# Rotary scores of two page groups as 64-row products on both row halves

## What was changed

The rotary product leaves the `score` step and becomes a step of its own, `rope`, after the scores of every odd group. It serves two groups, that is two banks, with four products of 64 rows and 256 columns: the upper row half holds a group's first two pages and the lower its last two. First the upper half works for the even group's bank and the lower for the odd group's; then, when the last of these has ended, the other way round. VectorE spreads the turned rotary keys to 256 columns instead of 512, into four buffers instead of two, and takes the maxima of both groups after the pair. The copies of a turned latent wait for the end of the latent products alone.

```diff
+    cols["even4"] = (i[:, None] // 32) % 2 == np.arange(2)[None, :]
...
-        RTB = [halves[0][:, 0:512], SMALL[:, 1024:1536]]
+        RTB = [halves[0][:, 256 * i:256 * i + 256] for i in range(2)] + [SMALL[:, 1024 + 256 * i:1280 + 256 * i] for i in range(2)]
...
                 yield "score", n
+                if g % 2:
+                    yield "rope", n
...
                     for ct in range(2):
                         pe.wait_ge(*at("c_turned_a" if ct == 0 else "c_turned", (n, ct)))
-                        mm(pe, ps, QLS[:, ct, b, :], cT[:, ct * 512:ct * 512 + 512], ct == 0, False)
-                    pe.wait_ge(*at("c_turned", (n, 2)))
-                    mm(pe, ps, QRS[:, b, :], RTB[n % 2], False, True).then_inc(*to("score_done", (b, g)))
+                        ins = mm(pe, ps, QLS[:, ct, b, :], cT[:, ct * 512:ct * 512 + 512], ct == 0, False)
+                    ins.then_inc(*to("latent_done", (b, g)))
+                elif kind == "rope":
+                    b, g = divmod(n, 4)
+                    for i in range(2):
+                        for x in range(2):
+                            m = n - 1 + (i + x) % 2
+                            rows, cols = slice(64 * x, 64 * x + 64), slice(256 * x, 256 * x + 256)
+                            pe.wait_ge(*at("c_turned", (m, 2)) if i == 0 else at("rope_half", (b, g, 1)))
+                            ins = mm(pe, of(("score",) + divmod(m, 4))[:, cols], QRS[rows, b, :], RTB[m % 4][rows, :], False, i == 1)
+                            ins.then_inc(*(to("score_done", (b, g)) if i else to("rope_half", (b, g, x))))
...
                     if n >= 2:
-                        act.wait_ge(*at("score_done", divmod(n - 2, 4)))
+                        act.wait_ge(*at("latent_done", divmod(n - 2, 4)))
...
                     if n >= 2:
-                        dve.wait_ge(*at("score_done", divmod(n - 2, 4)))
+                        dve.wait_ge(*at("latent_done", divmod(n - 2, 4)))
...
-                    dve.tensor_tensor(RTB[n % 2].rearrange("p (j t) -> p j t", j=4),
-                                      of(("turn", n, 2))[:, 0:P].unsqueeze(1).broadcast_to([P, 4, P]),
-                                      mla_const("group4").unsqueeze(2).broadcast_to([P, 4, P]), ALU.mult)\
+                    if n >= 4:
+                        dve.wait_ge(*at("score_done", ((n - 4) // 4, (n - 4) % 4 | 1)))
+                    dve.tensor_tensor(RTB[n % 4].rearrange("p (j t) -> p j t", j=2),
+                                      of(("turn", n, 2))[:, 0:P].unsqueeze(1).broadcast_to([P, 2, P]),
+                                      mla_const("even4").unsqueeze(2).broadcast_to([P, 2, P]), ALU.mult)\
                        .then_inc(*to("c_turned", (n, 2)))
-                elif kind == "score":
-                    b, g = divmod(n, 4)
-                    dve.wait_ge(*at("score_done", (b, g)))
-                    if b and g == 0:
+                elif kind == "rope":
+                    b, last = divmod(n, 4)
+                    dve.wait_ge(*at("score_done", (b, last)))
+                    if b and last == 1:
                         dve.wait_ge(*at("s_maxr", b - 1))
-                    dve.tensor_reduce(SMX[:, g:g + 1], of(("score", b, g)), AX.X, ALU.max).then_inc(*to("s_gmax", (b, g)))
+                    for g in (last - 1, last):
+                        dve.tensor_reduce(SMX[:, g:g + 1], of(("score", b, g)), AX.X, ALU.max).then_inc(*to("s_gmax", (b, g)))
```

More of the change, by code:

```diff
@@ L87, in constants @@
         for k, v in cols.items():
-            if (k in ("swap", "spread", "group4", "causal", "causal8", "cos", "sin")) == mla:
+            if (k in ("swap", "spread", "group4", "even4", "causal", "causal8", "cos", "sin")) == mla:
                 v = np.asarray(v, np.float32)
@@ L126 @@
     "prompt_attention_products": "ps_done pt_done po_done ot_done",
-    "sample_attention_products": "turn_done score_done sp_done s_values ol_done",
+    "sample_attention_products": "turn_done latent_done rope_half score_done sp_done s_values ol_done",
     "norm_rstd": "rstd_ln rstd",
@@ L3093, in pe_mla @@
             for kind, n in mla_order():
-                b, g = divmod(n, 4) if kind in ("turn", "score") else (n, 0)
+                b, g = divmod(n, 4) if kind in ("turn", "score", "rope") else (n, 0)
                 cT = CTB[n % 2]
```

## What the kernel has to compute

```python
def mla_attend_sample(q_lat, q_rope, c, kr, pages_c, pages_kr, page_table):
    c_past = pages_c[page_table].reshape(B, -1, C).astype(c.dtype)
    kr_past = pages_kr[page_table].reshape(B, -1, MLA_ROPE).astype(kr.dtype)
    s_past = jnp.einsum('bqhc,bkc->bhqk', q_lat, c_past) + jnp.einsum('bqhr,bkr->bhqk', q_rope, kr_past)
    s_new = jnp.einsum('bqhc,bkc->bhqk', q_lat, c) + jnp.einsum('bqhr,bkr->bhqk', q_rope, kr)
    ...
    s = jnp.concatenate([s_past.astype(jnp.float32), s_new], axis=-1) * MLA_SCALE
    pr = jax.nn.softmax(s, axis=-1).astype(c.dtype)
    return jnp.einsum('bhqk,bkc->bqhc', pr[..., :P], c_past) + jnp.einsum('bhqk,bkc->bqhc', pr[..., P:], c)
```

## The kernel as it stood

| what | value |
|---|---|
| median of 3 runs | 2973.45 us (2968.43 to 2973.81) |
| the profiled execution, its own time | 2973.65 us |
| span of the profiled execution | 2972.0 us |
| granted clock of TensorE, mean | 0.97 |
| TensorE busy | 2805.1 us (94%) |
| VectorE busy | 1486.1 us (50%) |
| ScalarE busy | 1069.7 us (36%) |

### Profiler output for the unedited kernel

One profiled execution on the slowest core, in us unless ns is written; L12 is line 12 of the kernel. 1 busy time (PEld: TensorE's weight loads), 2 busy tenths in 40 slices (PEclk: granted clock), 3 DMA queues, 4 the chain that ended last, 5 costly groups with the idle time before them and its releaser, 6 DMA issues.

```text
span 2972.0 us, 58833 instructions
## 1 busy us (share of the span) xinstructions
PE 2805.1 (94%) x22823; PEld 2229.6 (75%) x22823; DVE 1486.1 (50%) x3081; ACT 1069.7 (36%) x3237; POOL 563.1 (19%) x703
## 2 busy tenths in 40 slices
PE   7999989999988899999999899999998999999998
PEld 4778758897765567898766778768896679857888
DVE  7554447632343317662642454317645874446761
ACT  2234334422432214431655444224422134324431
POOL 0013110063222200044100221110061003210044
PEclk9999999999999999999999997699999999999999
DMA  5420124344222313443433003434441430123442
GB/s 153 157 64 6 43 65 142 128 137 114 70 79 80 106 58 119 136 132 108 141 102 105 6 15 113 128 104 141 130 137 58 134 114 5 24 54 127 131 127 82
DMA packets 356657, 287.84 MB, mean 97 GB/s; under 512 B 74700, under 2 KB 352764, under 8 KB 355996
## 3 DMA queue, kind: packets, MB, share of 16 engines
q1 hardware_dynamic: 337456, 267.03, 29.3%
q10 hardware_dynamic: 14828, 14.93, 1.5%
q0 software_dynamic: 4096, 2.11, 0.4%
HBM read 263.29 MB, written 20.73 MB: 96 GB/s over the span
## 4 chain that ended last, share of the span: by engine, by line
PE 86%; DVE 6%; issue 2%; ACT 2%; SPq 1%; DMA 1%; POOL 1%; ACTq 0%; POOLq 0%; DVEq 0%
PE bank L358 84%; SPq L2929 1%; DMA arena<-cache_mla_latent 1%; PE bank L3103 1%; POOL arena L1627 1%; PE bank L3126 0%; DVE h L1966 0%; DVE post_scaled L471 0%; DVE x L474 0%; PE bank L1579 0%; DVE small L1398 0%; DVE arena L1514 0%; DVE arena L1516 0%; DVE h L1965 0%; DVE h L453 0%
## 5 line engine op out<-in xcount | busy, mean ns | idle before, releaser
L358 PE MATMUL bank<-h,weights 128*128 128x320 f32 (+2 forms) x3152 | 796.0, 411 | 17.8 <-ACT h L440 17.8
L358 PEld LDWEIGHTS bank<-h,weights 128*128 128x128 f32 (+1 forms) x3152 | 572.1, 190 | 230.1 <-issue 32.1
L358 PE MATMUL bank<-arena,weights 128*128 128x320 f32 (+5 forms) x3088 | 672.5, 378 | 14.8 <-DVE arena L1516 6.8
L358 PE MATMUL bank<-arena 128*128 128x160 f32 (+7 forms) x5074 | 663.2, 294 | 9.7 <-DVE arena L2728 5.1
L358 PEld LDWEIGHTS bank<-arena,weights 128*128 128x128 f32 (+2 forms) x3088 | 508.7, 189 | 161.8 <-issue 27.5
L358 PEld LDWEIGHTS bank<-arena 128*128 128x128 f32 (+2 forms) x5074 | 566.3, 176 | 35.9 <-issue 10.8
L1627 POOL TENSOR_TENSOR arena<-arena,consts 128x256 f32<-128x256 f32 x162 | 118.8, 738 | 765.9 <-DVE arena L1954 450.2
L551 POOL TENSOR_TENSOR arena<-weights 128x512 f32<-128x512 f32 (+1 forms) x48 | 59.1, 1231 | 727.3 <-DMA weights<-ffn_w_down 632.0
L358 PE MATMUL bank<-h,arena 64*64 64x64 f32 (+3 forms) x2944 | 165.4, 229 | 12.2 <-POOL arena L1627 10.4
L358 PEld LDWEIGHTS bank<-h,arena 64*64 64x64 f32 (+1 forms) x2944 | 143.0, 141 | 18.0 <-POOL arena L1627 14.1
L874 DVE SCALAR_TENSOR_TENSOR arena<-arena,params 128x336 f32<-128x336 f32 x176 | 108.0, 614 | 65.8 <-ACT arena L734 56.9
(11 more groups left out here) (366 smaller groups left out, 3756.5 us busy)
## 6 DMA issues: line engine op xcount, KB each, us to landing
weights<-ffn_w_up SPq DMA_DIRECT2D x88, 1024.0 KB, 5.1
weights<-ffn_w_down SPq DMA_DIRECT2D x32, 1024.0 KB, 5.4
weights<-rw_wrkv SPq DMA_DIRECT2D x24, 1024.0 KB, 5.3
weights<-gdn_w_in SPq DMA_DIRECT2D x24, 1024.0 KB, 5.4
arena<-cache_mla_latent SPq DMA_DIRECT2D x128, 128.0 KB, 2.3
weights<-ffn_w_down SPq DMA_DIRECT2D x16, 768.0 KB, 5.0
weights<-rw_wo SPq DMA_DIRECT2D x8, 1024.0 KB, 5.3
weights<-gdn_wo SPq DMA_DIRECT2D x8, 1024.0 KB, 5.7
```

The costliest lines, as they stand in the source:

```text
L358: return pe.matmul(out, lhsT, rhs, start=first, stop=last, skip_group_check=True)
```

## Expected

The prediction took work behind TensorE's wait for the next sample's pages to count: 9.2 us in six samples plus 1.3 us in the first and last, +10.5 us on 2973.45 us, so 2984 us, range 2976 to 2991.

## Measured

Run time stayed within half a per cent, up by 0.31%.

The changed kernel takes 2981.1 us (median of 20 runs) against 2971.86 us before: 1.0031 times as long, 95% interval 1.002 to 1.0041, so 9.2 us slower. The forecast was 2984 us, 10.5 us above the 2973.45 us that it started from. TensorE and VectorE are both a little less busy than before, and the kernel is slower all the same.

What follows compares the result with a forecast made beforehand.

Steps and rivals of the forecast that it cites:

- What counts is what stands behind the page wait: Samples' stage: TensorE awaits the next sample's pages in six samples, 14.0 us in all; work ahead is hidden, work behind counts.
- Of the pair's eight passes six slots stay: Pair's eight 0.23 us passes on TensorE: issued in order, two of every four overlap, leaving six slots, 1.37 us.
- 1.75 us for a pair: Whole pair on TensorE: six slots of 1.37 us plus the 0.38 us changeover, against 0.91 us for one product.
- The changeover, 0.38 us: Between the pair's halves: the second waits for the first to end, 0.17 us of tail plus 0.21 us weight load.
- +0.84 us: Behind the page wait a pair replaces one product: 1.75 less 0.91 us.
- The second maximum, +0.69 us: VectorE's maximum of the even group now also stands behind the page wait, adding 0.69 us.
- The samples without a page wait, 0.65 us each: First and last sample await no pages and save the even group's product too: about +0.65 us each, 1.3 us.
- 1.53 us: Each of six samples awaiting pages pays this for pair and even group's maximum behind the wait, 9.2 us in all.

## Looking back

### Why the prediction was nearly right

**The main cause.** The rotary products of two groups became the pair, four products of 64 rows that run two at a time, one on each row half. It ends in the place of the odd group's product, and the even group's maximum now waits for the pair as well. Both lengthen the chain of work that stands behind the arrival of the next sample's pages. Where TensorE's clock stays up, the chain takes 9.74 us instead of 8.55 us from the turning that waits for the pages to the turning of the softmax weights, half of the 1.19 us by the pair (its second two products must wait for the first two) and half by the second maximum. That is 7.2 us in the six samples that wait for pages; with about 1.1 us in each of the other two it makes 9.4 us, and the kernel became 9.2 us slower (2981.1 against 2971.86 us). When the turning that waits for pages was moved behind these scores in both kernels, the change cost only 2.5 us (2962.24 against 2959.76 us).

**What counts is what stands behind the page wait: right.** The forecast held that TensorE time saved ahead of the wait is lost in it and that only longer work behind it counts; the move of the wait, 2.5 us instead of 9.2 us, shows it. The saved time itself was small: with a pair in the place of two products TensorE reached the wait 0.14 us earlier. The sum of the waits rose from 14.0 to 17.4 us, but mostly because the pages came later in the execution that was profiled; with the even group's maximum taken ahead of the pair, and the same products ahead of the wait, it was 12.6 us.

**Of the pair's eight passes six slots stay: wrong, the halves overlap completely.** The pair's four products are two passes each. The forecast held that passes are issued in order, let only two of every four run at the same time and came to 1.75 us for a pair. Narrow views of the changed kernel's timeline at one pair show the first two passes of a half, then all four; below them the groups of two neighbouring stretches, 971.15 to 971.20 us and 971.20 to 971.25 us:

```profile
970.88 0.49 PE L359 MATMUL bank<-post_scaled,arena 64*128 64x256 f32 x2
...
970.88 0.70 PE L359 MATMUL bank<-post_scaled,arena 64*128 64x256 f32 x4
...
L359 PE MATMUL bank<-post_scaled,arena 64*128 64x256 f32 x2 | 0.5, 480 | 0.0
...
L359 PE MATMUL bank<-post_scaled,arena 64*128 64x256 f32 x4 | 0.7, 428 | 0.0
```

Four passes end 0.21 us behind two, and 0.21 us is one pass of 256 columns (half of the 0.43 us between the loads of two 512-column passes). The profile models the ends of products, but the starts say the same: the third and the fourth pass start together, within the 0.05 us of the last stretch and 0.32 us after the first two, which start within 0.01 us of each other. In the trace the first two are the ones that wait for a semaphore and the last two the ones that signal one, so the first passes of both products run side by side, then the second passes: the second product did not wait for the first one's second pass. So a half streams for 0.43 us and the pair for 0.86 us, what one 128-row product took. The Trainium skill, "TensorEngine Tiling (Array Packing)", section "Tiling Modes", says that different tiles can execute in parallel; the trace agrees.

**The changeover, 0.38 us: right, but not the only gap.** The second half's weight load starts 0.79 us after the first's, 0.43 us of it streaming, so the changeover took 0.36 us; the load row names TensorE itself as what it waited for, for 0.50 us. The forecast left out that going from 128-row to 64-row products and back is not seamless either: the first 64-row load starts 0.76 us after the load before it ended, where 128-row loads follow 0.24 us after one another. The profile puts this down to VectorE's spreading of the rotary keys, but that had ended 0.63 to 2.2 us earlier in the pairs at full clock, and the 0.76 us were the same in all of them. After the second half the next 128-row load comes 0.63 us after that half began, 0.20 us more than it streams. In the Trainium skill, same page and section, changing the tiling mode drains TensorE; the trace agrees with these gaps. From the first load to the next work of TensorE a pair takes 1.43 us. Against one product that moves the maximum by 0.60 us where +0.84 us was forecast: the overlap was taken too low, and the gaps at both ends, which make up for part of it, were not seen.

**The second maximum, +0.69 us: right, 0.60 us measured.** Two maxima in a row take 1.29 us, not twice 0.69 us. With the products of before and only the maxima put together, the chain took 9.14 us and the kernel 2980.42 us, 1.0025 times the kernel before.

**The samples without a page wait, 0.65 us each: too low.** The forecast had the even group's saved product pay for the pair there (its own terms, 1.75 less 1.83 plus 0.69 us, make 0.61 us). In the first sample, from the first turning to the turning of the weights, it is 23.20 us instead of 22.15 us, so +1.05 us (with the page waits filled 23.28 us instead of 22.14 us). In the last, from the turning of the weights of the sample before to its own, it is 24.65 us instead of 23.55 us, so +1.10 us: a pair with its changeover and gaps takes nearly what two products took, and pair and second maximum stand on its chain as well.

**The sum.** Six samples at 1.20 us instead of 1.53 us and two at about 1.1 us instead of 0.65 us make 9.4 us instead of 10.5 us, with 9.2 us measured. One size was taken too high and the other too low, so that the forecast came this close is in part luck.

**What stays open.** The share of each part is read from the chains, not from the times of the launch. With the even maximum taken early, so that only the pair is left behind the wait, the chain took 9.14 us, but the kernel 2980.82 us, 10 us above the kernel before, where 4.8 us were expected. With most of each page wait filled by products that nothing reads, which kept TensorE's clock up, the same comparison gave -0.8 us, and pair and maximum together 6.4 us. Both numbers lie 3 to 6 us under the chains.

The profiled executions, one of each kernel, tell where the launches differ. From the first turning to the last turning of the weights (832.99 to 1061.97 us in the kernel before) they took 228.98 us before the change, 231.99 us with the pair alone behind the wait, 232.56 us with the second maximum alone, and 241.37 us with both; with filled waits 224.43 us, 227.32 us (pair alone) and 234.98 us (both). So in this stretch one part costs 2.9 to 3.6 us and both cost over 10 us. What the chains at full clock don't explain of it is mostly the lower clock behind the waits (3 to 5 us in each kernel whose waits are not filled) and the pages, which came 2.2 us earlier with the pair alone and 2.6 us later with both, in sum. The rest of the span, where the edits change nothing, took between 2741.4 and 2754.8 us in these executions: it scatters by more than any part costs. Filling the waits, too, took 4.55 us off this stretch of the kernel before and nothing off the launch (2972.92 against 2971.5 us). That the chains' 9.4 us and the measured 9.2 us agree this well is therefore luck in part. Why the rest of the span scatters, and whether the change itself delays the pages, no run tested.

### What to carry to other kernels

Find the last wait of a ring of stages and ask of each moved instruction on which side of it it lands: a cheaper product is worth nothing ahead of a transfer that is waited for, and a longer tail behind it costs in every turn of the ring. Pairing two units of work to share an engine makes the first one's consumers (here a maximum) wait for the second, so add the consumer's time to the price. Row halves that run together save streaming only as long as no half must wait for the other: here 0.86 us of streaming was saved per pair, and a changeover of 0.36 us and the gaps at both ends took all but 0.14 us of it.

### What the runs showed of the hardware

Two 64-row products on different row halves, writing to different banks, ran fully at the same time (four passes 0.70 us, two 0.49 us; the first two start within 0.01 us, the other two 0.32 us later, again together). Going over from 128-row to 64-row products cost a gap of 0.76 us between weight loads, where it is 0.24 us otherwise. That two row halves may not use one bank at a time, as the Trainium skill says in "TensorEngine Tiling (Array Packing)", section "Restrictions and Gotchas", was tried in no run here.

TensorE's granted clock fell behind some page waits and not behind others, and the length of the wait did not decide it: in the changed kernel it fell behind one of 2.46 us and not behind one of 2.92 us. In the kernel before it had waited 3.16 us for pages at 906.81 us, and in the 6 us that followed the granted clock was 0.52, the lower level of 1.2 GHz for nearly all of them; soon after it was back at 2.4 GHz (each row: a stretch, its length, busy us of PE, PEld, DVE, ACT and POOL, then the granted clock, the share of the DMA engines and GB/s):

```profile
907.00:913.00 6.00, 6.00 (x15) 3.56 (x15) 1.29 (x2) 0.60 (x1) 2.98 (x6) 0.52 0.08 17
914.00:920.00 6.00, 5.01 (x27) 2.99 (x25) 3.05 (x7) 4.33 (x13) 2.67 (x6) 1.00 0.07 15
```

The chain of that sample took 11.46 us instead of 8.55 us; one more took 10.23 us, the other four 8.55 us. In the changed kernel three of the six waiting samples took 11.3 to 11.4 us and the others 9.74 to 9.75 us; with products in the waits all six took 9.75 us. The Trainium skill, "TensorE: Matmul & The Clock Gate", Part 1, says that the default state is throttled and activity releases the throttle; the trace agrees in that the clock fell behind waits, came back with the work that followed and stayed up where products filled the waits.
